# A decoder block on eight cores: eight residual buffers, the first norm's scale and shift on ScalarE, and four MLP panels run ahead of tile 2

**Profile.** The page is one execution under the profiler, slowest core; times in us unless marked ns, Lnnn a source line. Parts: engine busy times, 40 slices in busy tenths (PEclk is TensorE's granted clock), DMA queues, the critical chain, the costliest instruction groups (busy, mean ns, idle before and its releaser), DMA issues.

```text
span 3616.1 us, 59468 instructions; the slowest of 8 cores (3590.3 to 3616.1 us)
## 1 busy us (share of the span) xinstructions
PE 3223.0 (89%) x21806; PEld 2039.9 (56%) x21878; DVE 1297.4 (36%) x2159; ACT 1121.0 (31%) x2063; POOL 415.5 (11%) x604
## 2 busy tenths in 40 slices
PE   3898899999998698999959999955999999999859
PEld 2453466666665344555526666633666666666536
DVE  0245546666655102331221111344333333200253
ACT  0345545555557112453331111222111111100132
POOL 1000000000010000000001000563000000133430
PEclk9999999999999899999969999977999999999979
DMA  7711111111135314332035443488444444254424
GB/s 114 132 32 41 32 27 27 27 28 28 28 60 99 83 36 85 63 65 47 1 67 97 89 93 65 97 113 107 76 76 74 74 76 79 52 108 98 97 58 112
DMA packets 88171, 249.70 MB, mean 69 GB/s; under 512 B 11032, under 2 KB 45304, under 8 KB 85456
## 3 DMA queue, kind: packets, MB, share of 16 engines
q0 software_dynamic: 44736, 190.75, 30.3%
q1 hardware_dynamic: 43152, 55.15, 6.6%
HBM read 411.10 MB, written 25.32 MB: 121 GB/s over the span
## 4 chain that ended last, share of the span: by engine, by line
PE 79%; DMA 7%; DVE 5%; ACT 4%; issue 4%; SPq 0%; DVEq 0%; POOL 0%; ACTq 0%; POOLq 0%
PE ps L463 14%; PE ps L879 11%; PE ps L980 8%; PE ps L925 8%; PE ps L936 8%; PE ps L714 7%; PE ps L495 5%; PE ps L733 5%; DMA arena<-xo 3%; PE ps L651 3%; PE ps L676 3%; PE ps L995 3%; PE ps L902 1%; DMA arena<-convb 1%; DVE arena L1777 1%
## 5 line engine op out<-in xcount | busy, mean ns | idle before, releaser
L463 PE MATMUL ps<-arena 128*128 128x342 bf16 (+1 forms) x3406 | 703.2, 345 | 34.1 <-DMA arena<-wk 8.8
L463 PEld LDWEIGHTS ps<-arena 128*128 128x128 bf16 x3456 | 333.0, 99 | 287.3 <-issue 54.4
L1166 ACT ACTIVATE arena<-ps,arena 128x342 bf16<-128x342 f32 (+1 forms) x648 | 338.8, 544 | 248.6 <-PE ps L676 241.1
L879 PE MATMUL ps<-arena 128*128 128x342 bf16 x2688 | 398.2, 310 | 19.4 <-DMA arena<-wma 9.8
L879 PEld LDWEIGHTS ps<-arena 128*128 128x128 bf16 x2688 | 262.5, 98 | 155.1 <-issue 20.7
L925 PE MATMUL ps<-arena 128*128 128x342 bf16 x2112 | 321.4, 310 | 18.7 <-ACT arena L1314 18.7
L936 PE MATMUL ps<-arena 128*128 128x342 bf16 (+1 forms) x2112 | 316.8, 308 | 0.0
L1400 DVE TENSOR_TENSOR arena<-arena 128x684 f32<-128x684 f32 (+1 forms) x296 | 256.1, 865 | 147.6 <-ACT arena L1166 144.9
L980 PE MATMUL ps<-arena 128*128 128x342 bf16 (+1 forms) x2112 | 305.8, 307 | 0.0
L925 PEld LDWEIGHTS ps<-arena 128*128 128x128 bf16 x2112 | 207.1, 98 | 126.1 <-issue 19.6
L714 PE MATMUL ps<-arena 128*114 128x512 bf16 x1152 | 264.7, 383 | 5.4 <-DMA arena<-wv 5.4
(11 more groups left out here) (185 smaller groups left out, 3161.6 us busy)
## 6 DMA issues: line engine op xcount, KB each, us to landing
arena<-wg POOLq DMA_DIRECT2D x44, 512.0 KB, 5.1
arena<-wu POOLq DMA_DIRECT2D x44, 512.0 KB, 5.1
arena<-wd POOLq DMA_DIRECT2D x32, 704.0 KB, 7.7
arena<-wfox POOLq DMA_DIRECT2D x24, 512.0 KB, 5.1
arena<-xp POOLq DMA_DIRECT2D x6, 2048.0 KB, 51.4
arena<-xn POOLq DMA_DIRECT2D x24, 512.0 KB, 43.5
arena<-wv POOLq DMA_DIRECT2D x5, 2048.0 KB, 16.9
arena<-xo SPq DMA_DIRECT2D x48, 171.0 KB, 4.1
```

Of the source, the lines that this page charges most:

```text
L463: m = nc.tensor.matmul(ps[i][:, 0:n], lhsT=w[:, dc * 128:(dc + 1) * 128], rhs=src(dc), start=(dc == 0), stop=(dc == DC - 1))
L879: m = nc.tensor.matmul(ps[i][:, 0:TT], lhsT=p[:, dc * 128:(dc + 1) * 128], rhs=rhs, start=(dc == 0), stop=(dc == kc - 1))
L1166: nc.scalar.activation(out=p[0:m_, :], in_=ps[i][0:m_, 0:TT], func=AF.Exp, scale=SCL, bias=bias[0:m_, :]).then_inc(*is_free(*item))
```

**Starting point.**

- time, median of 3 runs: 3616.87 us
- the profiled execution's own time: 3617.09 us
- its span, slowest core (core 6): 3616.1 us
- spans of the eight cores: 3590.3 to 3616.1 us
- TensorE busy with matmuls: 3223.0 us, 89%
- output projection, first matmul: 2278.8 us
- its 768 matmuls: 114.4 us busy, about 2.36 us for a group of 16
- VectorE's residual add, 2250 to 2600 us: 24.2 us busy, 100.5 us idle before it, 86.3 of that until a residual load
- GpSimd, one add to the sum / to the sum of squares / one scale and shift: 912 / 1013 / 851 ns
- ScalarE, one square / one scale and shift to bf16: 575 / 672 ns
- loads issued by SyncE, 2300 to 2500 us: 171 KB of residual each, 3.2 us to landing
- stores of a quarter tile in it: 684 KB each, 13.2 us to landing
- weight panels in it: 512 KB each, 11.7 to 17.0 us to landing
- VectorE, a convolution over 682 tokens, from its first operation to the up product behind its GELU: 4.1 us (2494.83 to 2498.95)

**Reference program.**

```python
# D_MODEL 2048, D_FF 5632, CONV_W 3, ALPHA = 2 ** 0.25
def layer_norm(x, g, b):
    mu = jnp.mean(x, -1, keepdims=True)
    var = jnp.mean(jnp.square(x - mu), -1, keepdims=True)
    return (x - mu) * lax.rsqrt(var + LN_EPS) * g + b

def conv_gated_mlp(x, w_gate, w_up, conv_w, conv_b, w_down):
    g = causal_dwconv(x @ w_gate, conv_w, conv_b)   # width 3 along the tokens
    h = jax.nn.gelu(g) * (x @ w_up)
    return h @ w_down

# one layer
mix = token_mixers(...)            # ends with merged @ w_out
x = layer_norm(ALPHA * x + mix, ln1_g, ln1_b)
ffn = conv_gated_mlp(x, w_gate, w_up, conv_w, conv_b, w_down)
x = layer_norm(ALPHA * x + ffn, ln2_g, ln2_b)
x = x + jax.nn.sigmoid(x @ w_ple_gate) * (p @ w_ple_proj)
```

**Change tried.** There are eight residual buffers in place of three, each with a semaphore of its own, and eight loads are issued ahead. The scale and shift of the normed fp32 tile (`affine`), which GpSimd did, is done by ScalarE, one column behind its bf16 twin. In the output projection the statistics of the tile before come after the third group instead of the second, and the 16 norm turns are spread over 13 groups. Four MLP panels instead of two run on tiles 0 and 1 first, with the statistics of tile 2 behind the second gate group and one norm turn per group; tile 2 of these four follows. Since the gate buffers are now used again before tile 2 comes, the last two gate columns of each are kept in `CARRY` and copied back. Left out of the diff is the line `NF = 4`.

```diff
--- before.py
+++ after.py
@@ -373,12 +375,16 @@
     r = S1AT_R.again()
     RT = [r.get([128, DC, TT]) for _ in range(2)]
     r = R_T.again()
-    XF = [r.get([128, TT]) for _ in range(3)]
+    XF = [r.get([128, TT]) for _ in range(4)]
     SQ = [r.get([128, TT]) for _ in range(2)]
     MU, VR = r.get([128, TT]), r.get([128, TT])
+    CARRY = r.get([128, NF, 2])
     r = Region(XO_R.off + 24576, 32832 - 24576)
     AS = [r.get([128, TT]) for _ in range(2)]
     AQ = [r.get([128, TT]) for _ in range(2)]
+    XF += [r.get([128, TT]) for _ in range(2)]
+    r = Region(XP_R.off + 94304, 98304 - 94304)
+    XF += [r.get([128, TT]) for _ in range(2)]
 
     r = S1AT_R.again()
     HBa = r.get([128, 22, NREAL], BF16)
@@ -426,6 +432,7 @@
     pv_done = Sig(b, "pv_done", "pe")
     sp_in = [Sig(b, "sp_in%d" % i, "sp") for i in range(8)]
     sp_out = [Sig(b, "sp_out%d" % i, "sp") for i in range(8)]
+    xf_in = [Sig(b, "xf_in%d" % i, "sp") for i in range(8)]
 
     turns = []
 
@@ -905,13 +912,11 @@
                 turn("wo", dch, qt)
                 alias(("w used", "wo", dch), "full", "wo", dch, qt)
                 if qt:
-                    if dch == 1:
+                    if dch == 2:
                         pe_stats(1, qt - 1, AS[(qt - 1) % 2], AQ[(qt - 1) % 2], TT)
-                    if dch > 1:
-                        turn("norm", 1, qt - 1, dch - 2)
-                    if dch == DC - 1:
-                        turn("norm", 1, qt - 1, 14)
-                        turn("norm", 1, qt - 1, 15)
+                    if dch > 2:
+                        for k in range((dch - 3) * 16 // 13, (dch - 2) * 16 // 13):
+                            turn("norm", 1, qt - 1, k)
 
     def x1b(dc, qt, skip=0):
         return X1b[:, qt, dc * TT + skip:(dc + 1) * TT]
@@ -940,23 +945,27 @@
         alias(("w used", "u", fc), "full", "up", fc, qt)
 
     def tensor_mlp():
-        pe_stats(1, 2, AS[0], AQ[0], TT)
         k = 0
-        for fc in range(2):
+        for fc in range(NF):
             for f in (pe_gate, pe_up):
                 for qt in range(2):
                     f(fc, qt)
-                    for _ in range(2):
-                        turn("norm", 1, 2, k)
+                    if k:
+                        turn("norm", 1, 2, k - 1)
+                    elif qt:
+                        pe_stats(1, 2, AS[0], AQ[0], TT)
+                    if qt or k:
                         k += 1
                 if f is pe_gate:
                     turn("conv", fc, 0, 682)
-        assert k == DC
-        for fc in range(2):
+        turn("norm", 1, 2, DC - 2)
+        turn("norm", 1, 2, DC - 1)
+        for fc in range(NF):
             pe_gate(fc, 2)
             turn("conv", fc, 682, 1024)
             pe_up(fc, 2)
-        for fc in range(2, FC):
+        assert k - 1 == DC - 2
+        for fc in range(NF, FC):
             for qt in range(3):
                 pe_gate(fc, qt)
             turn("conv", fc, 0, 1024)
@@ -1313,6 +1322,10 @@
                 if ln == 1:
                     nc.scalar.activation(out=x1b(dc, qt), in_=RT[qt % 2][:, dc, :], func=AF.Identity, scale=ln1g[:, dc:dc + 1],
                                          bias=ln1b[:, dc:dc + 1]).then_inc(act_out.sem, act_out.tick(("X1b", 1, qt, dc)))
+                    for k in ([dc - 1] if dc else []) + ([dc] if dc == DC - 1 else []):
+                        act.wait_ge("X1b", 1, qt, k)
+                        nc.scalar.activation(out=RT[qt % 2][:, k, :], in_=RT[qt % 2][:, k, :], func=AF.Identity, scale=ln1g[:, k:k + 1],
+                                             bias=ln1b[:, k:k + 1]).then_inc(act_out.sem, act_out.tick(("affine", 1, qt, k)))
                 else:
                     o, n = OUTT[qt]
                     nc.scalar.activation(out=X2b[:, dc, o:o + n], in_=R2[:, dc, o:o + n], func=AF.Identity, scale=ln2g[:, dc:dc + 1],
@@ -1321,7 +1334,9 @@
                 fc, qt = it
                 i = b.bank(*item)
                 act.wait_ge("full", *item)
-                if fc > 1:
+                if fc > 1 and fc < NF and qt < 2:
+                    act.wait_ge("carry", fc - 2)
+                elif fc > 1:
                     act.wait_ge("conv", fc - 2, 1024)
                 if fc < 2:
                     act.wait_ge("gate buffers")
@@ -1729,9 +1744,10 @@
                 dve.wait_ge("xf in", 1, dch, qt)
                 if qt == 0 and dch == 0:
                     dve.wait_ge("full", "bg", DC - 1, 2)
+                    dve.wait_ge("full", "bf", DC - 1, 2)
                 if qt == 2:
                     dve.wait_ge("x1 saved", 0, dch // 4)
-                nc.vector.scalar_tensor_tensor(out=RT[qt % 2][:, dch, :], in0=XF[n % 3], scalar=ALPHA, in1=ps[i][:, 0:TT], op0=ALU.mult,
+                nc.vector.scalar_tensor_tensor(out=RT[qt % 2][:, dch, :], in0=XF[n % 8], scalar=ALPHA, in1=ps[i][:, 0:TT], op0=ALU.mult,
                                                op1=ALU.add).then_inc(*is_free(*item))
             elif what == "dn":
                 dch, qt = it
@@ -1786,8 +1802,14 @@
                     nc.vector.tensor_scalar(out=g[:, 0:2], in0=g[:, 0:2], scalar1=halo[:, 0:1], scalar2=None, op0=ALU.mult).then_inc(
                         dve_out.sem, dve_out.tick(("halo", fc)))
                     dve.wait_ge("halo", fc)
-                if fc > 1:
+                if fc > 1 and hi == 682:
+                    dve.wait_ge("free", "up", fc - 2, 1)
+                elif fc > 1:
                     dve.wait_ge("free", "up", fc - 2, 2)
+                if lo:
+                    dve.wait_ge("carry", fc)
+                    nc.vector.tensor_copy(out=g[:, lo:lo + 2], in_=CARRY[:, fc, :]).then_inc(dve_out.sem, dve_out.tick(("carried", fc)))
+                    dve.wait_ge("carried", fc)
                 nc.vector.tensor_scalar(out=cv, in0=g[:, lo:hi], scalar1=convw[:, fc, 0:1], scalar2=convb[:, fc:fc + 1], op0=ALU.mult,
                                         op1=ALU.add).then_inc(dve_out.sem, dve_out.tick(("c0", fc, hi)))
                 dve.wait_ge("c0", fc, hi)
@@ -1796,12 +1818,14 @@
                 dve.wait_ge("c1", fc, hi)
                 nc.vector.scalar_tensor_tensor(out=cv, in0=g[:, lo + 2:hi + 2], scalar=convw[:, fc, 2:3], in1=cv, op0=ALU.mult,
                                                op1=ALU.add).then_inc(dve_out.sem, dve_out.tick(("conv", fc, hi)))
+                if hi == 682:
+                    nc.vector.tensor_copy(out=CARRY[:, fc, :], in_=g[:, hi:hi + 2]).then_inc(dve_out.sem, dve_out.tick(("carry", fc)))
             elif what == "up":
                 fc, qt = it
                 o, n = OUTT[qt]
                 i = b.bank(*item)
                 dve.wait_ge("full", *item)
-                dve.wait_ge("gelu", fc, 682 if fc < 2 and qt < 2 else 1024)
+                dve.wait_ge("gelu", fc, 682 if fc < NF and qt < 2 else 1024)
                 if fc in (0, 10) and qt == 0:
                     for g in range(4):
                         dve.wait_ge("x1 saved", 2 if fc else 1, g)
@@ -1914,10 +1938,8 @@
                 if qt == 2 and 4 <= dch < 15:
                     load_mlp(panels[np_], ("w used", "wo", dch))
                     np_ += 1
-            elif what == "norm" and it[0] == 1:
-                pool_affine(*it)
             elif what == "gate":
-                while it[0] > 1 and it[1] == 0 and np_ < min(it[0] * 2 + 10, len(panels)):
+                while it[0] >= NF and it[1] == 0 and np_ < min(it[0] * 2 + 10, len(panels)):
                     load_mlp(panels[np_], None)
                     np_ += 1
             elif what == "dn":
@@ -1984,11 +2006,8 @@
 
     def pool_affine(ln, qt, dc):
 
-        if ln == 1:
-            R, g, be = RT[qt % 2][:, dc, :], ln1g, ln1b
-        else:
-            o, n = OUTT[qt]
-            R, g, be = R2[:, dc, o:o + n], ln2g, ln2b
+        o, n = OUTT[qt]
+        R, g, be = R2[:, dc, o:o + n], ln2g, ln2b
         pool.wait_ge("X1b", ln, qt, dc)
         nc.gpsimd.tensor_scalar(out=R, in0=R, scalar1=g[:, dc:dc + 1], scalar2=be[:, dc:dc + 1], op0=ALU.mult, op1=ALU.add).then_inc(
             pool_out.sem, pool_out.tick(("affine", ln, qt, dc)))
@@ -2056,13 +2075,13 @@
                 sp.wait_ge("free", "OX", 3, 8)
                 for h in range(8):
                     sp_load(4, OF[:, h, :], of_d[h], ("of in",))
-                for n in range(3):
+                for n in range(8):
                     load_x(n)
             elif what == "wo":
                 n = it[1] * DC + it[0]
-                if n + 3 < 48:
+                if n + 8 < 48:
                     sp.wait_ge("free", "wo", *it)
-                    load_x(n + 3)
+                    load_x(n + 8)
             elif what == "norm" and it[0] == 1:
                 _, qt, dc = it
                 if dc % 4 == 3:
@@ -2092,9 +2111,10 @@
 
     def load_x(n):
         qt, dch = n // DC, n % DC
-        if n < 3:
+        if n == 0:
             sp.wait_ge("of free for x")
```

(4 more changed lines are left out.)

**Forecast.** After the change DMA was to be what stays as the limit, with TensorE still waiting some 25 us; a gain of 66 us, less 2 us for clock, gave 3553 us, range 3528 to 3582.

**Outcome.** About level: a run takes 0.46% less time than it did.

The changed kernel takes 3601 us (3600.8 to 3601.7) against 3616.87 us: a ratio of 0.9954, 95% interval 0.9934 to 0.9973. That is 17 us, where 64 were forecast.

A forecast was written before the change was run, and what follows sets the result against it.

The forecast's parts named there:

- TensorE idles 85.6 us for late sums and a late norm: Where the change acts, TensorE waits 66.9 us for sums (three residual buffers, GpSimd's work) and 18.7 for normed tile 2.
- Eight buffers and the affine on ScalarE take away nearly all of the 66.9 us: Ahead of the norm statistics of tiles 1 and 2, the change removes nearly all of TensorE's 66.9 us wait for sums.
- DMA has 22.6 MB to move at 131 to 158 GB/s, so tile 1 is saved near 2425 to 2435 us: Until the first MLP tiles are done, loads, panels and stores need 145 to 170 us of DMA from 2279.
- TensorE starts the MLP near 2394 us and has 16 groups to run ahead: At the MLP's start, TensorE has 37.8 us of groups to run before tile 2, so waits some 25 us in all.
- Tile 2 is ready 32 us behind the save of tile 1 and makes TensorE wait some 25 us: VectorE's norms of tile 2 stand behind the first up product, which waits for that save; tile 2 ready near 2457.
- The other side, a choked output stage and starved panels at 3630 us: Rival: in-order ScalarE and SyncE's store-then-load order choke the output stage, fuller DMA starves panels; 3630 us, no separate chance given.

**Why the prediction was wrong.**

The prediction was 3553 us (3528 to 3582), and the kernel takes 3601. The main cause: about half of the idle time that the change was credited with came from something that it leaves alone. It is the way the first norm's saves lie in device memory: rows of 1368 bytes that start at multiples of 8 bytes, 4104 bytes from one partition to the next. In the changed kernel they landed in 16.3 us (median of twelve; 21.3 for the eight up to 2470 us), the DMA was full beside them at as little as 93 GB/s, and the residual loads that share it came late. With the same changed kernel and bytes, but rows that start at multiples of 512 bytes and are 1536 apart, the saves landed in 5.5 us, and the time fell to 0.9818 of the kernel before (0.9801 to 0.9835), where the change alone reaches 0.9954. With one run of 5472 bytes per partition they landed in 4.0 us and the kernel took 3556 us, 0.982 of the kernel before beside it.

Step by step:

- *TensorE idles 85.6 us for late sums and a late norm.* Right as a reading, but the cause was put on three buffers and GpSimd's load. The kernel before with nothing changed but the layout of its saves (one run of 5472 bytes per partition) idles 44.6 us there and takes 3583.1 us (one time), 0.9865 of what it takes beside it. The other 41 us were the saves.
- *Eight buffers and the affine on ScalarE take away nearly all of the 66.9 us.* This step failed. The waits for the sums did go, and 53.5 us came back as one wait for the normed tile 1. Issuing a load earlier does little when it then needs up to 54 us to land: the last one was issued at 2396 us instead of 2435 and used at 2450.5 instead of 2460.0. With three buffers and the rest of the change kept, that wait was 54.0 us, and the ratio to before 0.9986 (0.9956 to 1.0016).
- *DMA has 22.6 MB to move at 131 to 158 GB/s, so tile 1 is saved near 2425 to 2435 us.* This step failed too. The DMA was rightly named as what stays, and it was full, but the rate was read as its limit when it was the rate of a DMA slowed by how its writes lie. With the saves laid out in either of the two other ways the window from 2400 to 2420 us carried 189 and 233 GB/s at the same full share, against 156. The sum has a slip of its own: 145 to 170 us from 2279 end at 2424 to 2449, and the rest was worked out from the lower end alone; from the upper end the same steps give some 3577 us, an estimate, still too low. Bytes were the wrong measure: saves cut to 8 of 342 tokens with the same row starts gave 0.9942 (0.9924 to 0.9959), nothing beyond the change's own gain.
- *TensorE starts the MLP near 2394 us and has 16 groups to run ahead.* This step failed too, and it is the one that turned a late load into lost time. The MLP began at 2399, but after one group it needed tile 1 normed, and the last norms of tile 1 stand in VectorE's order behind the residual adds of tile 2, which waited for the loads. The prediction put the wait for tile 1 at nothing and let only its save hold VectorE back, behind which TensorE could have gone on. So TensorE waited 66.7 us in all and not 25.
- *Tile 2 is ready 32 us behind the save of tile 1 and makes TensorE wait some 25 us.* There is such a wait, but it is 11.9 us (18.7 before) and hangs on something else. VectorE did not wait for that save at all. The norm of tile 2 starts from its statistics, which ran at 2460 us behind the second gate group, and its last column came 45 us later, with four convolutions among it instead of three; the fourteen groups in between cover 33 us of that. That fits the 11.9 us that the wait has also with one-run saves, where the statistics ran at 2414 us.
- *The other side, a choked output stage and starved panels at 3630 us.* It did not happen. The output projection ran without a hole, and no gate or up group waited for a panel.

The gain that there was, 17 us, is seen in one pair of numbers: the first gate group on tile 2 starts at 2505.7 us with 16 groups done, where it started at 2505.1 with 8. Holding nine of the panels back showed that they compete: the wait for tile 1 fell from 53.5 to 22.7 us, but the time only to 3593.9 us (one time, 0.992 of the kernel before beside it), as the save of tile 1 and a late panel took nearly half of it back.

Left open: what the affine on ScalarE brings by itself, what the saves would cost in another queue than the loads', and which property of the layout counts. Rows that start at multiples of 8 bytes and are 4104 bytes apart are dear; rows of the same length that start at multiples of 512 and are 1536 apart are cheap. So it is not the number or length of the rows, but whether it is the start or the distance is not shown. Single runs that start at multiples of 32 are cheap too, but they are also fewer and longer, so 32 is not shown to be enough for rows of 1368 bytes.

**What to carry to other kernels.**

A DMA share near 1 is not a bandwidth limit until the GB/s beside it is compared with other full stretches: full at 93 GB/s meant dear transfers here, and how the rows of the writes lie in device memory is a cheap thing to look at. Try another layout of a scratch tensor (here each tile in a block of its own, with its rows padded from 342 floats to 384) before adding buffers or moving work between engines: in the kernel before, saves in one run per partition alone were worth 49 us, where the whole change brought 17. And when norms of one tile are put between the adds of the next in an engine's order, a late load of the next tile holds back the tile before it; count the run-ahead of TensorE from that.

**What the runs showed of the hardware.**

A write of 512 rows of 1368 bytes from SBUF to device memory landed in a median of 16.3 us with rows starting at multiples of 8 bytes, 4104 bytes apart from one partition to the next (11.4 in the kernel before), and in 5.5 us with starts at multiples of 512, 1536 apart, in otherwise the same kernel and stretch. Rows of 32 bytes with the old starts landed in 15.5 us, though their own packets took 11 ns on average. The price falls on what shares the DMA engines: residual loads of 171 KB fell from a median of 10.7 us to landing to 4.2 when only the saves' placement changed, and the mean packet of 1368 bytes, saves and loads together, from 146 to 76 ns with the padded rows, at the same median of 59 ns.

Of reads, the Trainium skill, "DMA: Bandwidth & Descriptors", section "How a descriptor splits into AXI transactions", says that one that does not start at a multiple of 256 bytes is fetched from the boundary below, and pays for the bytes that it doesn't use. If writes paid in that way alone, a row of 1368 bytes would cost at most a fifth more, an estimate from that section; the measured ratio of the landings is 3, in a DMA shared with loads and with the time in the queue in it, and that of the mean packets 1.9, so here the measurement decides. The loads kept their own unaligned starts in every run, and no run here tries them aligned.
